# The delta rule of a two-block transformer kernel on 64x64 chunk tiles instead of 128x128 ones, with its decays spread by DMA, a decay row among the attention keys, and one wider product in the expert loop

## The edit

The chunk matrices of the delta rule become 64x64 tiles, two of them one above the other on the partitions (chunk c of the pair on partitions 64c to 64c+63), with eight heads side by side in 512 columns; a product of a head is two matmuls, each with 64 rows in, 64 out, and with different row and column halves of the array. Operands for the products over features are transposed for two heads at a time. The products of states go two heads or two chunks at a time in the same way. The cumulative sums reach all partitions by a DMA to DRAM and one back, GpSimd subtracts and masks, and ScalarE takes one exponential, in the middle of the second attention. In the first attention the decays of the keys are written by DMA as a further row of the keys (partition 64 for even heads, 0 for odd ones, against a row of ones in the padded queries), and the two decay products per head go. In the expert loop the last gate and up products (256 columns each) become one product of 512 columns, with the transposes of the piece before inside it.

```diff
+            pool.wait_ge(S("nl_ready"), 1)
+            pool.dma_start(dr["decays"], NL[0:HEADS, :]).then_inc(S("nl_out"), 16)
+            pool.wait_ge(S("nl_out"), 16)
+            pool.dma_start(KT[DH:DH + 1, :, :], dr["decays"][0:HEADS:2, :].unsqueeze(0)).then_inc(S("nl_rows"), 16)
+            pool.dma_start(KTO[0:1, :, :], dr["decays"][1:HEADS:2, :].unsqueeze(0)).then_inc(S("nl_rows"), 16)
...
+            pool.wait_ge(S("gc_ready"), 1)
+            for c in range(2):
+                pool.dma_start(dr["sums"][c].rearrange("t h i -> h t i"),
+                               GTR.rearrange("p (t c i) -> p t c i", t=TT, c=2)[:, :, c, :]).then_inc(S("sums"), 16)
+            pool.wait_ge(S("sums"), 32)
+            pool.wait_ge(S("b_used"), 14)
+            for c in range(2):
+                pool.dma_start(SPARE[c * CHUNK:(c + 1) * CHUNK, 6144:7168],
+                               dr["sums"][c].rearrange("t h i -> (t h i)").partition_broadcast(CHUNK)).then_inc(S("sums"), 16)
+            pool.wait_ge(S("eg"), 3)
+            for c in (1, 2):
+                for par in range(2):
+                    half = slice(par * DH, (par + 1) * DH)
+                    gl = GLAST[half, c, par:GH:2].unsqueeze(2).to_broadcast([DH, GH // 2, DH])
+                    nc.gpsimd.tensor_tensor(GI[c][half], UNIT64[half].unsqueeze(1).to_broadcast([DH, GH // 2, DH]), gl,
+                                            ALU.mult).then_inc(S("gi_ready"), 1)
+            pool.wait_ge(S("gi_ready"), 4)
+            pool.wait_ge(S("sums"), 64)
+            dt, gc = (a.rearrange("p t h s -> p (t h) s") for a in (DTC, GC.unsqueeze(3)))
+            nc.gpsimd.tensor_tensor(dt, dt, gc.to_broadcast([P, TT * GH, CHUNK]), ALU.subtract).then_inc(S("decay_steps"), 1)
+            pool.wait_ge(S("decay_steps"), 1)
+            nc.gpsimd.tensor_tensor(dt, dt, DECAYS.unsqueeze(1).to_broadcast([P, TT * GH, CHUNK]), ALU.add).then_inc(S("decay_steps"), 1)
...
+            act.wait_ge(S("decay_steps"), 2)
+            nc.scalar.activation(SPARE[:, 6144:7168], SPARE[:, 6144:7168], ACT.Exp).then_inc(S("dt_ready"), 1)
...
+                nc.scalar.activation(KTO[DH:P, 2 * n:2 * n + 2, :], KT[DH:P, 2 * n:2 * n + 2, :], ACT.Copy).then_inc(S("odd_keys"), 1)
...
+            def decayed(n, tt, dst):
+
+                bank = filled(dve, post, (n, tt))
+                ins = nc.vector.tensor_tensor(dst[:, tt], by_chunk(bank), DTC[:, tt], ALU.mult)
+                s, k = let_go(post, (n, tt), ins)
+                dve.wait_ge(s, k)
 
...
             for lv in range(1, LEVELS):
                 if lv < LEVELS - 1:
                     for tt in range(TT):
                         masked(tt, lv + 1)
                 for tt in range(TT):
+                    for n, dst in (("XZ", XI), ("ZW", WI)):
+                        if n == "XZ" and lv == LEVELS - 1:
+                            continue
+                        bank = filled(dve, post, (n, tt, lv))
+                        ins = nc.vector.tensor_tensor(dst[:, tt], dst[:, tt], by_chunk(bank), ALU.subtract)
+                        s, k = let_go(post, (n, tt, lv), ins)
+                        dve.wait_ge(s, k)
+                    dve.sem_inc(S("level"), 1)
...
-                            pay(nc.tensor.matmul(bank[:, 0:256], qs[:, h, P:2 * P], KT[:, h // 2, 0:256], start=True, stop=False))
-                            nc.tensor.matmul(bank[:, 256:384], qs[:, h, 0:P], KT[:, h // 2, 0:P], start=False, stop=False)
-                            for part in (NLH, NLL):
-                                nc.tensor.matmul(bank[:, 0:384], IDA[:, h:h + 1].to_broadcast([P, P]), part, start=False, stop=False)
+                            keys = (KT, KTO)[h % 2]
+                            pay(nc.tensor.matmul(bank[:, 0:256], qs[:, h, P:2 * P], keys[:, h // 2, 0:256], start=True, stop=False))
+                            nc.tensor.matmul(bank[:, 256:384], qs[:, h, 0:P], keys[:, h // 2, 0:P], start=False, stop=False)
...
                     if s == 5:
+                        product(ps[1], lambda: transposes(4))
...
-                        for n in ("XZ", "ZW") if lv < LEVELS - 1 else ("ZW",):
-                            bank = opened(pe, post, (n, tt, lv, q))
-                            for h in range(4 * q, 4 * q + 4):
-                                sl = slice(h * P, (h + 1) * P)
-                                lhs, rhs = (WI[tt], ZI[tt]) if n == "XZ" else (ZI[tt], WI[tt])
-                                ins = nc.tensor.matmul(bank[:, (h % 4) * P:(h % 4 + 1) * P], lhs[:, sl], rhs[:, sl], start=True, stop=True)
-                            closed(post, (n, tt, lv, q), ins)
...
-                    nc.tensor.matmul(bank[:, :].rearrange("p (h s) -> p h s", s=P), IDR, BDR.unsqueeze(1).to_broadcast([P, 4, P]),
-                                     start=True, stop=False)
-                    for h in range(4):
-                        ins = nc.tensor.matmul(bank[:, h * P:(h + 1) * P], ident[:, 4 * q + h:4 * q + h + 1].to_broadcast([P, P]),
-                                               GTP[:, tt * P:(tt + 1) * P], start=False, stop=h == 3)
...
+                bank = opened(pe, post, (n, tt))
+                for a in range(GH // 2):
+                    ins = nc.tensor.transpose(bank[:, a * P:(a + 1) * P], src[:, a * P:(a + 1) * P], ident)
+                closed(post, (n, tt), ins)
...
+                for a in range(GH // 2):
+                    for par in (sweep, 1 - sweep):
+                        c = par ^ sweep
+                        ins = nc.tensor.matmul(bank[half(c), 2 * a + par, :], KTt[half(par), tt, a, half(c)],
+                                               src[half(par), tt, a, half(c)], start=True, stop=True)
...
+            def tiles(bank, lhs, rhs, heads=range(GH)):
+
+                for h in heads:
+                    for c in range(2):
+                        ins = nc.tensor.matmul(bank[half(c), h - heads[0], :], lhs[half(c), h, :], rhs[half(c), h, :], start=True, stop=True)
+                return ins
 
...
+                    pe.wait_ge(S("ci_ready"), 2 * lv + tt + 1)
+                    if lv == 1:
+                        evacuated(("C0", tt))
+                    else:
+                        pe.wait_ge(S("level"), 2 * (lv - 2) + tt + 1)
+                    bank = by_chunk(opened(pe, post, ("Z", tt, lv)))
+                    closed(post, ("Z", tt, lv), tiles(bank, CI[lv % 2][:, tt], XI[:, tt]))
                 for tt in range(TT):
+                    evacuated(("Z", tt, lv))
+                    for n in ("XZ", "ZW") if lv < LEVELS - 1 else ("ZW",):
+                        bank = by_chunk(opened(pe, post, (n, tt, lv)))
+                        lhs, rhs = (WI, ZI) if n == "XZ" else (ZI, WI)
+                        closed(post, (n, tt, lv), tiles(bank, lhs[:, tt], rhs[:, tt]))
...
+            def state_product(name, c, h):
+
+                tt, rows, out = c // 2, half(c % 2), half(h % 2)
+                bank = states(ps[post.at[name][0]][:, 0:256])
+                kd, u, w = KD[rows, tt, h * DH:(h + 1) * DH], UW[rows, tt, h, 0:DH], UW[rows, tt, h, DH:2 * DH]
+                lhs, rhs = (kd, u) if name[0] == "B" else (w, kd)
+                return nc.tensor.matmul(bank[out, h // 2, :], lhs, rhs, start=True, stop=True)
...
+            for h in range(GH):
+                first, ins = state_product(("B", 0), 0, h), state_product(("B", 1), 1, h)
...
+            def from_state(c, par, a):
+                tt, k = c // 2, half(c % 2)
+                bank = by_chunk(ps[post.at[("o", tt)][0]])
+                return nc.tensor.matmul(bank[k, 2 * a + par, :], QDT[half(par), a, c * CHUNK:(c + 1) * CHUNK], ST[c][half(par), a, :],
+                                        start=False, stop=True, skip_group_check=True)
```

More of the change, by code:

```diff
@@ L116, in shape_constants @@
         c[:, CONST[n]:CONST[n] + P] = a
+    r, s = p % CHUNK, f[:, :CHUNK]
     for lv in range(LEVELS):
         size = 1 << lv
-        c[:, LEVEL0 + lv * P:LEVEL0 + (lv + 1) * P] = (
-            (p // (2 * size) == f // (2 * size)) & (p // size % 2 == 0) & (f // size % 2 == 1))
+        c[:, LEVEL0 + lv * CHUNK:LEVEL0 + (lv + 1) * CHUNK] = (
+            (r // (2 * size) == s // (2 * size)) & (r // size % 2 == 0) & (s // size % 2 == 1))
+    c[:, IDENT64:IDENT64 + CHUNK] = r == s
+    c[:, DECAY64:DECAY64 + CHUNK] = np.where(r <= s, 0.0, NEG)
     c[:, IOTA8:IOTA8 + EXPERTS] = np.arange(EXPERTS)
@@ L327, in build @@
                 post.add(("UW", tt, q))
[L328 to L334, removed]
+        for name in (("B", 0), ("B", 1), ("T", 1), ("B", 2), ("T", 2), ("QA", 3), ("QA", 1), ("QA", 2)):
+            post.add(name)
         for j in range(2):
@@ L479, in states @@
         def states(a):
[L480 to L485, removed]
+            return a.rearrange("p (a v) -> p a v", v=DH)
+        GI = [None] + [states(SPARE[:, 7168 + 256 * k:7424 + 256 * k]) for k in range(2)]
```

(140 more changed lines are left out.)

314 lines of the change are left out of this document (100 added, 214 removed).

## What the kernel has to compute

```python
def forgetting_attention(q, k, v, logf_cum):        # first block, 16 heads
    s = jnp.einsum("bhqd,bhkd->bhqk", qf[:, q0:q1], kf[:, :q1]) * scale
    s = s + logf_cum[:, :, q0:q1, None] - logf_cum[:, :, None, :q1]
    s = jnp.where(mask, s, -jnp.inf)
    ...

def gated_deltanet(...):                            # H, dh, C = 8, 64, 64; 4 chunks of 64 tokens
    g_cum = jnp.cumsum(to_chunks(g), axis=-1)
    decay = jnp.exp(jnp.where(causal, g_cum[..., :, None] - g_cum[..., None, :], -jnp.inf))
    m = jnp.where(strict, jnp.einsum('bhnid,bhnjd->bhnij', k_beta, kc) * decay, 0.0)
    a_mat = m + jnp.eye(C)
    rhs = jnp.concatenate([vc * bc[..., None], k_beta * jnp.exp(g_cum)[..., None]], axis=-1)
    uw = lax.linalg.triangular_solve(a_mat, rhs, left_side=True, lower=True, unit_diagonal=True)
    attn_intra = jnp.einsum('bhnid,bhnjd->bhnij', qc, kc) * decay
    def step(state, xs):
        v_new = u_c - jnp.einsum('bhck,bhkv->bhcv', w_c, state)
        o = jnp.einsum('bhck,bhkv->bhcv', q_c, state) + jnp.einsum('bhcs,bhsv->bhcv', a_c, v_new)
        state = state * gl[..., None, None] + jnp.einsum('bhck,bhcv->bhkv', k_c, v_new)
        return state, o
```

## Baseline

| | |
|---|---|
| median of three runs | 1679.54 us |
| profiled execution, own time | 1672.49 us |
| its span on the core | 1670.6 us |
| TensorE matmul busy | 1639.7 us (98%) |
| VectorE busy | 1239.7 us (74%) |
| ScalarE busy | 992.2 us (59%) |
| GpSimd busy | 106.3 us (6%) |
| DMA, mean over the span | 249 GB/s |
| chain that ended last | TensorE 88%, VectorE 9% |
| first transpose of the delta rule starts | 1360.4 us |
| first product after the delta rule starts | 1455.06 us |

### Profiler output for the unedited kernel

The page is one execution under the profiler, slowest core; times in us unless marked ns, Lnnn a source line. Parts: engine busy times, 40 slices in busy tenths (PEclk is TensorE's granted clock), DMA queues, the critical chain, the costliest instruction groups (busy, mean ns, idle before and its releaser), DMA issues.

```text
span 1670.6 us, 24525 instructions
## 1 busy us (share of the span) xinstructions
PE 1639.7 (98%) x9456; PEld 1427.2 (85%) x9456; DVE 1239.7 (74%) x1207; ACT 992.2 (59%) x1077; POOL 106.3 (6%) x97
## 2 busy tenths in 40 slices
PE   8999999999999999999999999999999999999998
PEld 6868999898878888888888888888879989979997
DVE  5986544565478988888888898888888478565554
ACT  4245334465457777878787777878774552344443
POOL 1020000000036000000000000000210000000000
PEclk9999999999999999999999999999999999999999
DMA  9405554453059898999989898989994400055450
GB/s 336 154 1 226 190 202 170 158 202 151 25 203 403 312 419 360 391 378 377 422 332 419 332 418 358 395 368 383 373 392 154 152 1 1 8 195 185 175 196 26
DMA packets 53175, 415.17 MB, mean 249 GB/s; under 512 B 6312, under 2 KB 6736, under 8 KB 11888
## 3 DMA queue, kind: packets, MB, share of 16 engines
q1 hardware_dynamic: 49872, 403.65, 61.6%
q0 software_dynamic: 3232, 10.53, 2.0%
HBM read 405.74 MB, written 8.42 MB: 248 GB/s over the span
## 4 chain that ended last, share of the span: by engine, by line
PE 88%; DVE 9%; issue 1%; ACT 1%; DMA 1%; DVEq 0%; SPq 0%; ACTq 0%
PE ps L2040 26%; PE ps L2042 26%; PE ps L2041 26%; DVE big L1816 2%; DVE f L1816 2%; PE ps L2568 1%; PE ps L2376 1%; PE ps L2114 1%; PE ps L2556 1%; DMA ring<-in_ws 1%; PE ps L2495 0%; PE ps L2098 0%; PE ps L2367 0%; PE ps L2128 0%; PE ps L2293 0%
## 5 line engine op out<-in xcount | busy, mean ns | idle before, releaser
L1051 DVE TENSOR_TENSOR wl<-raw,wh 128x2048 fp32r<-128x2048 f32 x194 | 444.3, 2293 | 60.3 <-ACT wh L1046 57.1
L2040 PE MATMUL ps<-wh,f_r 128*128 128x512 f32 (+1 forms) x1216 | 465.3, 383 | 2.0 <-DVE f_r L1782 1.7
L2041 PE MATMUL ps<-wl,f_r 128*128 128x512 f32 (+1 forms) x1216 | 459.8, 378 | 0.0
L2042 PE MATMUL ps<-wh,f_r 128*128 128x512 f32 (+1 forms) x1152 | 435.5, 378 | 0.0
L1046 ACT ACTIVATE wh<-raw 128x2048 fp32r<-128x2048 f32 x192 | 368.3, 1918 | 97.1 <-PE ps L2042 55.0
L2040 PEld LDWEIGHTS ps<-wh,f_r 128*128 128x128 f32 x1216 | 228.8, 188 | 45.0 <-DVE f_r L1782 1.9
L2041 PEld LDWEIGHTS ps<-wl,f_r 128*128 128x128 f32 x1216 | 229.0, 188 | 41.1
L2042 PEld LDWEIGHTS ps<-wh,f_r 128*128 128x128 f32 x1152 | 216.7, 188 | 40.8
L2040 PE MATMUL ps<-ht_t_r,wh 128*128 128x256 f32 x832 | 236.5, 284 | 1.3 <-DVE h_t_r L806 1.0
L2041 PE MATMUL ps<-h_t_r,wh 128*128 128x256 f32 x832 | 235.4, 283 | 0.0
L2042 PE MATMUL ps<-ht_t_r,wl 128*128 128x256 f32 x832 | 235.4, 283 | 0.0
(11 more groups left out here) (446 smaller groups left out, 2137.7 us busy)
## 6 DMA issues: line engine op xcount, KB each, us to landing
raw<-in_ws SPq DMA_DIRECT2D x195, 1024.0 KB, 10.7
raw<-in_ws SPq DMA_DIRECT2D x49, 2048.0 KB, 7.8
big<-in_ws SPq DMA_DIRECT2D x48, 1024.0 KB, 10.9
f<-in_ws SPq DMA_DIRECT2D x24, 1024.0 KB
ring<-in_ws SPq DMA_DIRECT2D x4, 2048.0 KB, 17.9
items<-big SPq DMA_DIRECT2D x8, 512.0 KB, 13.7
gb<-in_gains SPq DMA_DIRECT2D x5, 512.0 KB, 14.2
ring<-in_ws SPq DMA_DIRECT2D x2, 1024.0 KB, 12.8
```

The costliest lines, as they stand in the source:

```text
L1051: nc.vector.tensor_tensor(half_of(wl, h % SPLIT), ring_half(h % HALVES), half_of(wh, h % SPLIT).bitcast(F32), ALU.subtract).then_inc(S("sp ...
L2040: first = nc.tensor.matmul(bank, xh, h, start=start, stop=False)
L2041: nc.tensor.matmul(bank, xh, l, start=False, stop=False)
L2042: return first, nc.tensor.matmul(bank, xl, h, start=False, stop=stop)
```

## A guess before measuring

The prediction took TensorE to bound the kernel where the change acts, busy 44.70 of 45 us in the inverse's levels. Its terms, 25 + 11 + 6 + 4 - 2 = 44 us of gain, gave 1636 us, range 1625 to 1660.

## Measured

Faster: a run takes 2.5% less time than it did.

The changed kernel takes 1633.29 us in the median of four runs (1629.54 to 1636.41), beside 1678.97 us for the kernel before: a ratio of 0.9745, 95% interval 0.9721 to 0.9769, so 2.5% faster. The profiled execution has a span of 1629.9 us, 40.7 us less than before.

The account below looks back on a forecast made before the run.

Parts of the forecast that it names:

- the overlap: Small products in the delta rule: two 64x64 products run side by side on different array halves; alone, smaller products change nothing.
- a seam: Between two groups on different row halves, kernel before: L2586 and L2592 start 0.01 us apart, the hint for side-by-side running.
- The rivals: Halves don't overlap: whole gain about 20 us, 1659 us; or small products cost 0.112 us each: 1700 us, slower's chance 0.05.
- the forecast of 1659: Whole kernel if the array's halves don't overlap: levels give 2 us, the whole about 20; no separate chance given.
- the levels: Five levels of the inverse in the delta rule: each from 10.72 to 5.5 us, giving back 25 us.
- the tail: States and outputs behind the levels, 21 us up to 1455.06: loses 6 us and keeps its chain of evictions.
- The 11 us that the prediction booked ahead of the levels: The 22 us before the levels lose decay products and half the transposes, ending bound by VectorE's masks: 11 us less.
- The first term: Stretch before the levels in the delta rule: estimated 11 us less from its 22 us.
- The first attention: 32 products of 384 columns go: about 5 us scaled from 0.112 us per 256 float32r columns, 4 counted.
- The step that failed: Decay DMAs and GpSimd's work lie beside attention or value products and should be hidden.
- The expert product: Expert loop: product keeps its columns, so nothing, or a wait of up to 0.5 us in each of eight items.
- The sum of 44 us: Whole kernel's forecast gain: 25 + 11 + 6 + 4 - 2 = 44 us.

## Afterwards

### Why the prediction was right

**The main cause.** The kernel is 2.5% faster because 64x64 products on different parts of TensorE's array run at the same time. The size of the tiles by itself gains nothing: with all small products of the delta rule on one half of rows and columns, as many and as large as in the changed kernel, it took 1675.3 us against 1676.6 for the kernel before on the same chip, and 1633.9 for the changed one on another. An execution takes longer the lower its mean granted clock is, so the sound comparison is at the same clock, 0.993: 1678.0 to 1679.6 us before, 1675.3 and 1675.5 without overlap, 1633.9 and 1634.8 changed; at clocks of 0.995 and 0.996 the differences are alike. Of a gain of 44 us the overlap is worth 39 to 41, and all else in the change 3 to 5. The order of issue alone, one half of the array after the other in the inverse, made the kernel 13.8 us slower (1647.6).

The prediction named the overlap as the point on which the gain rests and took it from a seam where two products on different row halves started 0.01 us apart; it forecast 1636 us and 1633.3 were measured. The rivals fell: without overlap it had forecast 1659, and slower at 1700 if each small product cost as much as a large one. They cost 0.058 us in a row on one half and 5.84 / 192 = 0.030 us alternating, where a 128x128 one costs 0.112. The Trainium skill, page "TensorEngine Tiling (Array Packing)", section "Tiling Modes", says that different tiles can load weights and multiply in parallel; the trace agrees.

**Without overlap, the forecast of 1659 was too low.** It let the levels give back 2 us, and the transposes, the decay products and the tail the rest. Measured, a level without overlap takes 11.20 us against 10.72 before, and with the inverse alone on one half the kernel was at 1662.7; with everything on one half at 1675.3, only 3 to 5 us under the kernel before at the same clock. The 11 us that the prediction booked ahead of the levels to dropped decay products and halved transposes were in part overlap too: that stretch took 22.2 us before, 15.6 with everything on one half and 10.4 in the changed kernel, so 6.6 us come without overlap and 5.2 with it. The products of keys within chunks, for one, took 2.03 us for 80 instructions with overlap and 4.87 without. The gain of the tail was all overlap: 21.8 us before, 24.8 with everything on one half, 13.2 changed.

**The levels: 25 us forecast, 22.0 measured.** The level came out at 5.84 us, not 5.5, and the term that was too small is TensorE's own. The prediction took 0.054 us per 64x64 instruction, as the mean over a group of 32; that group holds a seam at which three of its instructions run beside three others. Between seams they were 0.058 us apart in the kernel before, and with everything on one half as well. So TensorE needs 96 x 0.058 = 5.6 us a level and not 5.2. The other 0.2 us is one gap per level, in front of the second Z product, which starts 0.16 us after VectorE's last subtraction of the level before ends. The last level forms one product fewer and gave back only 2.5 us (50.6 - 4 x 10.72 before, 28.6 - 4 x 5.84 after), where the forecast took all five alike. VectorE's and ScalarE's operations didn't halve in both size and number, as the prediction had it: the subtractions of a level went from eight to four and Z's evictions from four to two, at 128x512 elements as before (0.69 and 0.60 us each), and the two masks halved in size. VectorE is busy for 0.71 of the levels' time, against 0.75 before.

**Ahead of the levels and behind: 11 and 6 us forecast, 11.8 and 8.6 measured.** The first term held. The tail gained more than was booked; its products of states use all four quarters of the array, with four of them starting within 0.06 us, but what each of its parts gave was not tried.

**The first attention: 4 us forecast, 3.7 measured.** With the two decay products per head put back it was 3.7 us longer in the trace and the kernel 5.0 us slower in the median. The products took 0.35 us a head, 5.6 us in all; of the other 1.9, some 1.5 turned into waits of TensorE for ScalarE and VectorE (4.3 us in all, against 2.8 with the products). What follows it then gave 1.6 us back: the clock was at half, 1.2 GHz, for 3.4 us from 442.6 on, where before the change it stayed at 2.4 GHz. The drop came in every profiled execution of the changed kernel and its variants, also with the decay products put back and the attention as long as before, so the shorter attention isn't what sets it off; what does, no run here isolates.

**The step that failed: GpSimd's work on the decays, booked as hidden beside the attention, at nothing.** The second attention got 4.2 us longer. GpSimd's two operations of 128x1024 elements (1.90 and 2.67 us) held up VectorE: two products of 128x512 elements with both inputs in SBUF took 5.10 us instead of 1.29. ScalarE and TensorE wait behind VectorE there, TensorE for 3 us, and the clock was at half for 3.4 us behind it. That drop cost nothing that shows: in two runs that leave this attention as it is (the inverse's products issued one half of the array after the other, and all small products on one half) it didn't come, and the attention took 25.3 us all the same. With the two operations reduced to one column and every transfer and wait left in place, VectorE was back at 1.31 us, the clock stayed full, and the attention took 21.7 us; the kernel's median fell by 4.6 us, which by itself lies at the edge of the scatter. The 0.4 us left against 21.3 go with GpSimd's four products of 64x256, beside which two products of VectorE take 1.71 us instead of 1.29; that no run isolates. The Trainium skill, page "GPSIMD Engine Reference", section "Key points", says that GpSimd shares its SBUF interfaces with VectorE and contends with instructions of two SBUF inputs; the trace agrees, and shows the size. The engine has its own instruction stream, but its work isn't free for the neighbour.

**The expert product: a loss of 2 us forecast, a gain of 2.0 seen.** From the first to the last of the eight items, seven periods, the loop went from 656.2 to 654.5 us, 0.24 us an item, and four more traces with this loop show 654.1 to 654.5. The waits that were feared didn't appear, and the term "keeps its columns: nothing" was wrong: two products of 256 columns cost more than one of 512. In this loop they start 0.120 us apart, and those of 512 columns 0.227, so 24 products of 512 in the place of 48 of 256 save 24 x 0.013 = 0.3 us an item (estimated), as much as was seen. No experiment undid this part of the change, so it is not shown.

**Summed up,** too much was booked by 3 us for the levels, 4.2 for the second attention, 1.6 for the clock and 1.6 for the start of the kernel (why it got longer is open), and too little by 3.4 around the levels and 4 in the expert loop; they nearly cancelled, by luck. The sum of 44 us stands beside 40.7 between the two profiled executions, of which the one before had the higher clock, 45.7 between the medians and 44 at the same clock. The result is closer than its terms. The share of the gain that is overlap, the order's part in it, and GpSimd's cost were shown by runs; the dropped transposes and decay products gave 6.6 us together, and how much each of them gave was not tried.

### What to carry to other kernels

The block-diagonal tiles of this kernel gained nothing in the levels from being cut smaller (52.3 us against 50.6), and a lot from being cut smaller and issued so that neighbours lie on different quarters of the array (28.6); the order of issue is part of the algorithm (alternating heads and halves 5.84 us a level, halves in turn 9.05, one half 11.20). Before moving elementwise work to GpSimd, ask whether VectorE has instructions with two SBUF inputs at that time, and whether the chain runs through them. A pitch read from a group should be taken where nothing runs at once: here the mean of a group with a seam gave 0.054 us and the steady distance was 0.058, and this alone made the level 0.4 us too short in the forecast.

### What the runs showed of the hardware

Float32 products of 64x64 on one half follow each other every 0.058 us per instruction, so two take 0.117 us and one of 128x128 takes 0.112. In alternation over two quarters they start every 0.030 us on average, over four quarters every 0.014 to 0.02 us. TensorE doesn't start them strictly in the order of the program: in the kernel before, a product on the lower rows started at 1439.34, ahead of products issued before it on the upper rows (up to 1439.51). At such a seam three instructions of one group run beside three of the other, which hides 0.18 us.

Two VectorE products with two SBUF inputs, in the kernel after, of which the first began 0.1 us after a GpSimd operation of 128x1024, ended 3.8 us late, 0.6 us behind GpSimd's second operation.

The granted clock fell to half (1.2 GHz) behind the first attention, for 3.4 us or 6.8, in every profiled execution of the changed kernel and its variants, and never in that of the kernel before. In the routing stage, which no edit touched, it was at half for 6.8 us in the profiled executions of the kernels before and after and for 13.7 to 17.1 us in those of the five variants; from there to the second attention these took some 4 us more than the changed kernel. An execution's time follows its mean granted clock: the kernel before took 1673.2 to 1673.8 us at 0.996 and 1678.0 to 1679.6 at 0.993.
